# Order of the table set-up, a third input buffer, and the place of w_glu in a hybrid decoder block on 8 cores

### What does this kernel compute?

```python
mod = silu(c) @ w_mod + b_mod          # 6 rows of 2048: sh1, sc1, gt1, sh2, sc2, gt2
h = rmsnorm(x, g_mix) * (1 + sc1) + sh1
u, q, k, v = split(h @ w_in, 4)        # 1024 columns each
y_ssm = s5_mixer(u, ...)               # vg = gelu(state-space scan of u + d*u)
                                       # y_ssm = vg * sigmoid(vg @ w_glu + b_glu)
y_att = dilated_attention(q, k, v, positions)   # 3 bands, merged by softmax of lse
x = x + gt1 * (concat(rmsnorm(y_ssm), rmsnorm(y_att)) @ w_out)
h = rmsnorm(x, g_ffn) * (1 + sc2) + sh2
x = x + gt2 * ((silu(h @ w_gate) * (h @ w_up)) @ w_down)
out = rmsnorm(x, g_final)
```

### Which lines change?

In the set-up `powers()` is called before the masks, and the positions are loaded before three small tables. The modulation products 6 to 11 come at steps 39, 43, 47, 51, 55 and 63 (6 to 12 at 35 to 59 before), the rest in the mixer. The mixer has three `Ush` buffers; `v_in` comes after three chunks of the next projection, and `scan` after the tables and `lag0` on VectorE. `w_glu` is loaded in four parts into `wbig` in rounds 4 and 5; `vgT` has its parts 0 to 5 loaded ahead of gelu 6. GLU sums over channel tiles 0 to 5, then 6, start in the mixer's tail in six banks. The output stage's tiles move accordingly. The diff, cut to its core:

```diff
-        MOD_STEP = {s: n for n, s in enumerate([*range(3, 24, 4), *range(35, 60, 4)])}
+        MOD_STEP = {s: n for n, s in enumerate([*range(3, 24, 4), *range(39, 56, 4), 63])}
...
         def a_sp(sp):
             sp.dma_start(out=cs[:], in_=c_l[:, :]).then_inc(h_cs, 16)
+            sp.dma_start(out=posi, in_=pos[0:1, :].partition_broadcast(128)).then_inc(a_pos, 16)
             for dst, src in ((sre, s_re_l), (sim, s_im_l), (sdt, s_dt_l)):
                 sp.dma_start(out=dst, in_=src[:, :]).then_inc(t_in, 16)
-            sp.dma_start(out=posi, in_=pos[0:1, :].partition_broadcast(128)).then_inc(a_pos, 16)
...
+        Ush = [*Ush, yhalf[:, 3072:4096].bitcast(BF16).rearrange("p (g h m) -> p g h m", g=8, h=2)]
...
-        wgl = hview[:, 8192:16384].rearrange("p (k n) -> p k n", k=8)
+        wgl = wbig[:].rearrange("p a b -> p (a b)").rearrange("p (k n) -> p k n", k=8)
...
-        MOD_ROUND = {1: 14, 4: 15}
+        MOD_ROUND = {0: 13, 2: 14, 4: 15}
...
+                if ct == 6:
+                    sp.wait_ge(m_vw, 128 * 6)
+                    sp.wait_ge(m_proj, 32)
+                    for c2 in range(6):
+                        sp.dma_start(out=vgT[:, c2, :], in_=vgd[c2].rearrange("g c s x -> (g c) (s x)")).then_inc(m_vr, 16)
+                if ct == 7:
+                    sp.wait_ge(m_vw, 128 * 7)
+                    sp.dma_start(out=vgT[:, 6, :], in_=vgd[6].rearrange("g c s x -> (g c) (s x)")).then_inc(t_w, 16)
                 sp.wait_ge(m_gelu, ct + 1)
...
-                if ct == 6:
-                    sp.wait_ge(m_vw, 128 * 7)
-                    sp.wait_ge(m_proj, 32)
-                    for c2 in range(7):
-                        sp.dma_start(out=vgT[:, c2, :], in_=vgd[c2].rearrange("g c s x -> (g c) (s x)")).then_inc(m_vr, 16)
...
             def u_read(ct):
                 pool.wait_ge(m_uw[ct % 2], 16 * (ct // 2 + 1))
-                if ct >= 2:
-                    pool.wait_ge(m_y, ct - 1)
+                if ct >= 3:
+                    pool.wait_ge(m_y, ct - 2)
...
+                if ct == 4:
+                    pool.wait_ge(g_mm, 16)
+                for i in range(2 * ct - 8, 2 * ct - 6):
+                    if ct >= 4:
+                        pool.dma_start(out=wgl[:, 2 * i:2 * i + 2, :], in_=w_glu.rearrange("(kt p) n -> p kt n", p=128)[:, 2 * i:2 * i + 2, :]).then_inc(s_wgl, 16)
 
             pool.wait_ge(m_proj, 32)
-            pool.dma_start(out=wgl, in_=w_glu.rearrange("(kt p) n -> p kt n", p=128)).then_inc(s_wgl, 16)
-            pool.dma_start(out=wo_early(0), in_=wov[:, 0:4, :]).then_inc(late_w[0], 16)
             for i in range(2):
                 pool.wait_ge(m_tp[i], 128 * 4)
-            pool.wait_ge(g_mm, 16)
+            pool.dma_start(out=wo_early(0), in_=wov[:, 0:4, :]).then_inc(late_w[0], 16)
...
             for ct in range(8):
-                if ct == 6:
-                    lag0(7)
+                if ct < 6:
+                    tables(ct + 2)
                 if ct < 7:
-                    scan(ct + 1)
-                if ct < 6:
                     lag0(ct + 1)
                 if ct in MOD_ROUND:
                     mod_row(dve, MOD_ROUND[ct], 0)
-                if ct < 6:
-                    tables(ct + 2)
+                if ct < 7:
+                    scan(ct + 1)
+
+        def glu_bank(n):
+            return ps[(0, 1, 4, 5, 2, 3)[n % 6]]
+
+        def glu_part(pe, n, cts):
+            for ct in cts:
+                mm = pe.matmul(glu_bank(n), lhsT=wgl[:, ct, n // 2 * 128:n // 2 * 128 + 128], rhs=vgT[:, ct, n % 2 * 512:n % 2 * 512 + 512],
+                               start=(ct == 0), stop=(ct == 7))
+            if ct == 7:
+                mm.then_inc(s_glu, 1)
...
-            for ct in range(8):
-                if ct < 6:
-                    u_proj(ct + 2, range(1))
-                if ct == 6:
-                    lags(7)
-                if ct < 7:
-                    v_in(ct + 1)
-                if ct < 6:
-                    u_proj(ct + 2, range(1, 4))
-                    lags(ct + 1)
-                    if ct in MOD_ROUND:
-                        mod(MOD_ROUND[ct], ct + 2)
-                    g_turn(ct + 2)
+            for ct in range(6):
+                u_proj(ct + 2, range(3))
+                v_in(ct + 1)
+                u_proj(ct + 2, range(3, 4))
+                lags(ct + 1)
+                if ct in MOD_ROUND:
+                    mod(MOD_ROUND[ct], ct + 2)
+                g_turn(ct + 2)
                 y_all(ct)
-
+            lags(7)
+            y_all(6)
+            v_in(7)
+            pe.wait_ge(s_wgl, 64)
+            pe.wait_ge(m_vr, 96)
+            pe.wait_ge(m_uT, 64)
+            for n in range(2):
+                glu_part(pe, n, range(6))
+            pe.wait_ge(m_trc, 48)
+            pe.wait_ge(m_K, 32)
+            for n in range(2, 4):
+                glu_part(pe, n, range(6))
+            y_all(7)
+            pe.wait_ge(m_vfree, 8)
+            for n in range(4, 6):
+                glu_part(pe, n, range(6))
+            pe.wait_ge(t_w, 48)
+            for n in range(6):
+                glu_part(pe, n, range(6, 7))
...
         def g_pe(pe):
-            pe.wait_ge(s_wgl, 16)
-            pe.wait_ge(m_vr, 128)
-            for jt in range(8):
-                for hc in range(2):
-                    n = 2 * jt + hc
-                    if n >= 4:
-                        pe.wait_ge(s_gte, n - 3)
-                    for ct in range(8):
-                        mm = pe.matmul(ps[n % 4], lhsT=wgl[:, ct, jt * 128:(jt + 1) * 128], rhs=vgT[:, ct, hc * 512:(hc + 1) * 512],
-                                       start=(ct == 0), stop=(ct == 7))
-                    mm.then_inc(s_glu, 1)
+            pe.wait_ge(t_st[0], 528)
+            for n in range(16):
+                if n >= 6:
+                    pe.wait_ge(s_gte, n - 5)
+                glu_part(pe, n, range(7 if n < 6 else 0, 8))
...
-        xt2 = [xflat[:, 2048 * i:2048 * i + 2048] for i in range(3)]
-        hf2 = gf = xflat[:, 6144:8192]
+        xt2 = [xflat[:, 0:2048], xflat[:, 2048:4096], wbigf[:, 0:2048]]
+        hf2 = gf = wbigf[:, 2048:4096]
```

More of the change, by code:

```diff
@@ L598, in a_vec @@
             go(dve.tensor_scalar(out=sinT[:], in0=sinT[:], scalar1=nsgn, scalar2=None, op0=ALU.mult))
[L600 to L639, removed]
@@ L640, in a_vec @@
-            dve.tensor_copy(out=selt[:, 0:1], in_=selt[:, 1:2]).then_inc(a_setup, 1)
             def powers():
@@ L684, in a_vec @@
             powers()
+            go(dve.tensor_scalar(out=bq, in0=pid, scalar1=32.0, scalar2=None, op0=ALU.is_ge))
+            for k in (64.0, 96.0):
+                go(dve.tensor_scalar(out=mi, in0=pid, scalar1=k, scalar2=None, op0=ALU.is_ge))
+                go(dve.tensor_tensor(out=bq, in0=bq, in1=mi, op=ALU.add))
+            go(dve.scalar_tensor_tensor(out=mi, in0=bq, scalar=-32.0, in1=pid, op0=ALU.mult, op1=ALU.add))
+            t1c, t4c = col[:, 3:4], col[:, 4:5]
+            go(dve.scalar_tensor_tensor(out=t4c, in0=mi, scalar=4.0, in1=bq, op0=ALU.mult, op1=ALU.add))
@@ new lines, in a_vec @@
+            go(dve.tensor_scalar(out=t1c, in0=t4c, scalar1=4.0, scalar2=None, op0=ALU.mult))
+            for k in range(4):
+                go(dve.tensor_scalar_add(out=col[:, 8 + k:9 + k], in0=t1c, scalar1=float(k)))
+                go(dve.tensor_scalar_add(out=col[:, 12 + k:13 + k], in0=t1c, scalar1=float(k) - 128.0))
+            go(dve.tensor_scalar_add(out=col[:, 5:6], in0=t4c, scalar1=-128.0))
+            for n in range(2):
+                go(dve.tensor_scalar_add(out=col[:, 6 + n:7 + n], in0=mi, scalar1=64.0 + 32.0 * n))
@@ new lines, in a_vec, with outside @@
+            selneg = col[:, 16:17]
+            dve.wait_ge(a_in, 48)
+            go(dve.tensor_scalar(out=selneg, in0=selt[:, 1:2], scalar1=-1.0, scalar2=-NEG, op0=ALU.add, op1=ALU.mult))
+            def outside(dst, keys, newest, oldest):
+                w = keys.shape[1]
+                go(dve.tensor_scalar(out=mtmp[:, 0:w], in0=keys, scalar1=oldest, scalar2=NEG, op0=ALU.is_lt, op1=ALU.mult))
+                go(dve.tensor_scalar(out=dst, in0=keys, scalar1=newest, scalar2=NEG, op0=ALU.is_gt, op1=ALU.mult))
+                go(dve.tensor_tensor(out=dst, in0=dst, in1=mtmp[:, 0:w], op=ALU.add))
@@ new lines, in a_vec, with add_sel @@
+            for r in range(4):
+                outside(mask16[:, r, :], keyA, col[:, 8 + r:9 + r], col[:, 12 + r:13 + r])
+            def add_sel(t):
+                go(dve.tensor_scalar(out=t, in0=t, scalar1=selneg, scalar2=None, op0=ALU.add))
+            for n in range(2):
+                for r in range(4):
+                    mt = mask1[:, 2 * r + n, :]
+                    outside(mt, keyB[:, 0:128], col[:, 8 + r:9 + r], col[:, 12 + r:13 + r])
+                    if n == 0:
+                        add_sel(mt)
+                outside(mask4[:, n, :], keyB[:, 128:384], t4c, col[:, 5:6])
+                if n == 0:
```

(88 more changed lines are left out.)

### What does the profiler show before the change?

How to read it: one execution, slowest core, us unless ns; L and a number is a source line. 1 busy time by engine, 2 the same in 40 slices (tenths; PEclk the granted TensorE clock), 3 DMA queues, 4 the chain that set the end, 5 groups by cost and what they waited for, 6 DMA issues and landing times.

```text
span 2204.8 us, 28971 instructions; the slowest of 8 cores (2176.9 to 2204.8 us)
## 1 busy us (share of the span) xinstructions
PE 1812.0 (82%) x10320; PEld 872.2 (40%) x10320; DVE 844.5 (38%) x1544; ACT 595.0 (27%) x995; POOL 354.4 (16%) x396
## 2 busy tenths in 40 slices
PE   1415889999699787764478889999999999999997
PEld 0103435454245443332234334444444444444443
DVE  5637747787665425434146610000011111022034
ACT  1106635552256532342333310000000000010013
POOL 1000133331122222211134410000000000100100
PEclk8657999999899988886689989999999999999999
DMA  9995389872686857856784299555555553734646
GB/s 191 173 145 180 102 130 133 135 118 68 111 119 101 121 116 127 151 112 120 158 191 131 80 148 130 77 77 76 77 77 76 72 82 86 149 89 64 93 65 153
DMA packets 268141, 253.79 MB, mean 115 GB/s; under 512 B 78016, under 2 KB 244416, under 8 KB 260320
## 3 DMA queue, kind: packets, MB, share of 16 engines
q0 software_dynamic: 211232, 154.42, 49.9%
q1 hardware_dynamic: 56768, 97.52, 15.4%
HBM read 358.09 MB, written 33.91 MB: 178 GB/s over the span
## 4 chain that ended last, share of the span: by engine, by line
PE 63%; DMA 14%; DVE 10%; issue 5%; ACT 3%; POOL 2%; SPq 1%; DVEq 0%; POOLq 0%; ACTq 0%
PE ps L1815 28%; PE ps L1819 14%; DMA wbig<-w_mod 7%; PE ps L1290 5%; PE ps L841 4%; PE ps L1639 3%; PE ps L174 2%; PE ps L831 2%; DMA yT<-xb 2%; DMA Ush<-ud 2%; DMA vgd<-vgsh 1%; DVE yT L695 1%; POOL Ush L1086 1%; DMA kqT<-pos 1%; DVE Pt L774 1%
## 5 line engine op out<-in xcount | busy, mean ns | idle before, releaser
L1815 PE MATMUL ps<-yT,hT 128*128 128x512 bf16 x2816 | 610.3, 380 | 1.6 <-ACTq L141 1.6
L1815 PEld LDWEIGHTS ps<-yT,hT 128*128 128x128 bf16 x2816 | 276.0, 98 | 335.6 <-issue 4.9
L1754 DVE TENSOR_TENSOR actT<-ps,sg 128x512 bf16<-128x512 f32 x88 | 60.9, 692 | 554.0 <-PE ps L1815 554.0
L1819 PE MATMUL ps<-yT,actT 128*128 128x512 bf16 x992 | 217.0, 379 | 0.0
L1733 ACT ACTIVATE sg<-ps 128x512 f32<-128x512 f32 x88 | 52.5, 597 | 547.7 <-PE ps L1815 547.7
L841 PE MATMUL ps<-hT,wkqs 128*128 128x512 bf16 x768 | 175.3, 382 | 2.2 <-DVE mrow L182 1.9
L1819 PEld LDWEIGHTS ps<-yT,actT 128*128 128x128 bf16 x992 | 97.1, 98 | 117.0
L1290 PE MATMUL ps<-hT,wkqs 128*128 128x512 bf16 x512 | 123.6, 404 | 1.4 <-ACTq L141 1.4
L831 PE MATMUL ps<-wbig,hT 128*128 128x512 bf16 x512 | 119.3, 393 | 1.9 <-ACT V L488 1.9
L433 POOL TENSOR_TENSOR spare<-spare,sinT 128x512 f32<-128x512 f32 x48 | 60.9, 1269 | 335.6 <-ACT spare L504 335.6
L915 PE MATMUL ps<-hT 128*128 128x512 bf16 x128 | 45.4, 532 | 81.6 <-DMA hT<-w_mod 81.6
(11 more groups left out here) (297 smaller groups left out, 2336.7 us busy)
## 6 DMA issues: line engine op xcount, KB each, us to landing
wbig<-w_mod POOLq DMA_DIRECT2D x16, 2048.0 KB, 20.0
hT<-w_gate POOLq DMA_DIRECT2D x22, 1024.0 KB, 9.5
hT<-w_up POOLq DMA_DIRECT2D x22, 1024.0 KB, 13.6
hT<-w_mod POOLq DMA_DIRECT2D x8, 2048.0 KB, 33.6
yT<-w_down POOLq DMA_DIRECT2D x31, 512.0 KB, 7.5
wkqs<-w_in POOLq DMA_DIRECT2D x24, 512.0 KB, 12.9
cgd<-yT SPq DMA_DIRECT2D x64, 132.0 KB, 4.0
ctab<-cgd SPq DMA_DIRECT2D x8, 1056.0 KB, 7.8
```

Of the source, the lines that this page charges most:

```text
L1815: mm = pe.matmul(ps[bank], lhsT=wt[:, kt, f2 * 128:(f2 + 1) * 128], rhs=h2T[:, kt, tsl], start=(kt == 0), stop=(kt == KT - 1))
L1819: return pe.matmul(ps[tt], lhsT=actT[:, 4 * fb + fi, tt * 128:(tt + 1) * 128], rhs=wdslot(11 * dc + fb)[:, fi, :], start=(fb == 0 and fi = ...
```

### What were the times without the change?

| what | value |
|---|---|
| median of 3 runs | 2201.27 us (2201.07 to 2201.39) |
| profiled execution | 2206.46 us, span of its slowest core 2204.8 us |
| spans of the cores | 2176.9 to 2204.8 us |
| TensorE busy, whole span | 1812.0 us (82%), granted clock 0.913 |
| 0 to 165 us (set-up, modulation rows): PE / VectorE busy | 45.4 / 86.3 us |
| 57 to 89 us (masks): VectorE busy | 23.2 us in 78 instructions |
| DMA traffic in 119 to 127.5 us, and mean of 0 to 170 us | 24 to 25 GB/s, 174 GB/s |
| 580 to 640 us (steps 32 to 39): PE busy | 35.2 of 60 us |
| 733 to 784 us (end of attention): PE busy | 29.3 of 51 us |
| 805 to 990 us (six mixer rounds): PE, VectorE, ScalarE busy, DMA share | 135.7, 76.5, 68.9 us, 0.69 |
| 990 to 1067 us (tail of the mixer): PE busy, DMA share | 26.0 of 77 us, 0.72 |
| 1067 to 1138 us (GLU and start of the output projection): PE busy | 48.3 of 71 us |

### What did the forecast say?

The kernel's end was taken to hang on a single chain, each stage waiting for the last engine of the one before. Terms: -15 -33 -20 -25 = -93 us, less 15 us for closer weight loads: 2123 us, range 2085 to 2160.

### What happened to the run time?

Change in run time: -2.8%.

The changed kernel takes 0.9717 of the time before (95% interval 0.9645 to 0.9788), that is 2139 us against 2201.3 us. Its two undisturbed runs took 2132.24 and 2145.46 us; the other three of five fell into a slower state of the chip with a lower clock on one die, and such runs are left out of every time in this document. The profiled run took 2145.46 us. The median of the core spans fell from 2190.5 to 2125.2 us, by 65 us.

A forecast was written before the change was run, and what follows sets the result against it.

The forecast's parts named there:

- Set-up: Start of the kernel: powers ahead of the masks bring the first input tile sooner; about 15 of 32 us come through.
- Attention: Attention stage: waits for modulation weights on the chain get hidden, minus 23 us after step 33 and minus 10 us at the end.
- Rounds: State-space rounds of the mixer: third buffer and three projection chunks ahead of the state products cut Ush transfer idling, minus 20 us.
- Tail and GLU: After the rounds: w_glu away from the store, vgT loads issued earlier, GLU products partly in idle time; minus 20 and 5 us.
- The store of 19.6 us: Mixer's tail: the w_glu load no longer stands beside this store; part of the minus 20 us for the tail.
- the 5 us of the forecast: GLU stage: GpSimd's sums, 3.7 us each, then set the pace; minus 5 us.
- the 15 us taken off: Whole kernel: each gain moves weight loads closer together, so 15 us of the summed gain were taken off.
- The rival: Shorter rounds saturate DMA queues, w_glu pieces delay the rounds' transfers, w_out comes late: near 2215 us; slower was given 0.04.

### Why the prediction came out nearly right in sum and wrong in its parts

The measured 2139 us is 16 us above the 2123 us forecast. The main cause of the gain is the mixer's rounds: TensorE no longer waits there for the buffer `Ush` to be filled from DRAM (38.6 to 44.3 us on the eight cores before, 0.9 to 10.3 us after). With the three parts of the rounds undone (three chunks of the next projection ahead of the state products, the earlier release of the third buffer, the order on VectorE), and all else kept, the rounds went from 186.3 back to 221.7 us and the start of the channel mixer from 1198.6 to 1233.0 us: 34 us of the 65 us by which that start had moved. The next largest part lies behind the mixer's last output product, 18 us.

**Set-up: forecast 15 us, measured 3.5 us.** The step was that about 15 of the 32 us by which the powers move forward would come through. They moved forward by more, some 44 us: the masks left the way, and the positions, which the sum had put at nothing, landed 14 us faster. But the sync engine took 39.9 us to issue their second store while the DMA engines were full with modulation weights, and the input tile behind it started at 122 us instead of 128.5 us. The term was mis-sized, and two costs were put at nothing in it: this issue, and the input's wait for the seventh group of modulation products, which ran until 117 us. Even with a short issue the input could have started at most 11 us sooner than before. Nor does the program wait until the powers are written out, as the forecast says; the input's load only stands behind the issue of their stores. Its own transfer lost another 4.5 us (36.1 to 40.6 us). What each of these is worth alone was not tested.

**Attention: forecast 33 us, measured 14.3 us.** The step was that the waits of about 20 us for modulation weights would be hidden, 23 us in the middle and 10 us at the end. Two things failed. First, the 20 us were the lengths of the transfers, and TensorE works during a part of each: its waits for these weights were 31.8 us on the slowest core and 23.1 us in the median of the eight cores over the whole stage. They were hidden (2.1 us are left in the median), and the stage's last transpose came 23.1 us sooner, 19.6 us of it won in this stage. Second, moving the last product to step 63 put a 2 MB load just before the stage's end, and GpSimd's drain held all engines for 7.3 to 11.6 us until it had landed (0.49 us before); this takes back 5 to 7 us. With that load asked for behind the boundary the mixer began 12.8 us sooner, but its first state products did not, as a small load (`Bst`) that TensorE waits for ahead of them then took 32.1 us instead of 6.2 us behind it. With the modulation products at their old places and all else changed, the attention stage lost 14.7 us and the rounds won 8.1 us, so by the stretches this part of the change is worth 6.6 us in the end, little more than the few us by which the same stage differs between chips.

**Rounds: forecast 20 us, measured 33.7 us.** The mechanism was right: the transfers into Ush were the wait, and they left the chain. Too much was given back. With the old places of the modulation products the rounds took 178.2 us, 41.8 us below the kernel before, about as much as TensorE had waited for Ush. One more product there, with its weights, costs 8.1 us of that. A DMA share of 0.87 did not undo the gain. And one gain was put at nothing: as TensorE idled less, its mean granted clock rose from 0.85-0.88 to 0.89-0.95, and its projection products went from 404 to 389 ns, an estimated 7 to 8 us over 512 of them. With the parts of the rounds undone they took 396 to 407 ns again. The forecast named the buffer and the three chunks together: with the other part in place, the chunks carry 19.4 us and the earlier release 9.3 us.

**Tail and GLU: forecast 20 and 5 us, together 25 us; measured 15.1 us.** The tail forecast named the wrong line. The store of 19.6 us was to shrink because w_glu no longer stood beside it. It took 24.3 us, because a second w_out load stood in w_glu's place, and up to the last output product the tail lost 3 us. The gain came after that product: 18.1 us. The traces put it to vgT parts loaded before the last store and to GLU products done ahead. On the slowest core of each kernel the time from the last output product to the landing of the last vgT part went from 29.4 us (1047.6 to 1077.0) to 18.7 us (1001.4 to 1020.1), and from there to the issue behind which the output projection starts from 40.9 us to 35.8 us, the 5 us of the forecast: GpSimd's sums, 3.7 us each, pace it in both kernels. This was read from the traces and not tested by itself. With w_out asked for after the store, the store took 3.6 us and the stretch stayed the same, because GpSimd's drain then waited 26.7 us for those loads.

The Trainium skill says (DMA: Bandwidth & Descriptors, "Queues, rings and completion order") that each DMA engine takes the queues that have work for it in turn, a packet at a time. The traces are in line with this: the store of vgsh took 24.3 us beside two w_out loads of 2 MB and 3.6 us without them, so it was slowed but not shut out.

The four parts sum to 66.6 us, and 1.3 us are lost in the output projection (155.6 us before, 156.9 us after, from its first product to the first of the channel mixer), less than the spread.

That the sum came close is in part luck. The set-up, the attention stage and the tail fell short by 11.5, 18.7 and 9.9 us, the rounds gave 13.7 us more than forecast, and the 15 us taken off for weight loads that move closer together covered a little over half of the 26.4 us that were left.

**The rival, saturated DMA queues and a time near 2215 us,** did not come about, but a load has a hand in each of the three shortfalls: in the set-up, at the end of attention, and in the tail, a load that was moved off one wait was waited for elsewhere, or another load took its place.

### What carries over to other kernels?

A transfer on the chain is not a wait of its own length. Price it by what the engine waited (31.8 us for three transfers of 63.7 us here), and then ask where the transfer will be waited for next: 59.8 us of transfers on the chain gave 14.7 us at their place and 6.6 us at the end. A large load just ahead of a point where GpSimd drains is on the path, whoever uses its data. Where a turn through DRAM (store, load, use) holds up an engine, put independent matmuls in front of its user first (19.4 us here) and add a buffer second (9.3 us).

### What did the runs show of the hardware?

GpSimd's drain did not end before its own DMA loads had landed: 11.3 us with a load asked for 6 us before (it ended at 761.4 us, the load landed at 761.2 us), 26.7 us with two loads asked for just before it, 0.5 us with that load asked for behind the boundary. Issuing one store on the sync engine's queue took 39.2 to 41.0 us on the eight cores while the DMA share was 1.02 to 1.03, though the store before it was issued in 0.4 us, and 1.8 to 2.0 us in the kernel before, just after the traffic had fallen to 25 GB/s. A small load behind a large one in GpSimd's queue landed late: 256 KB asked for right behind 2 MB took 25.8 to 32.1 us, and 5.5 to 7.1 us without the 2 MB. TensorE's mean granted clock in the rounds rose from 0.85-0.88 to 0.89-0.95 when its waits of some 40 us went away, and a 128x512 product took 389 ns instead of 404 ns.
